# A bidirectional recurrence scan: joined output and state products, transposes in place of products, and a new order of blocks

## The edit

The values, inputs and keys are all turned to token rows by TensorE transposes of 128x128; before, values and inputs were turned by products with an identity, two per `j`. For that, the values of a chunk are first copied on GpSimd to a buffer that holds both directions (`set_values`), and the scaled inputs are written to such a buffer (`BF`). `forward` handles both groups in one call: the four transposes, at level 1 the turn of the values, and then both half products. The outputs' and the state's products with the same right side become one product with 64 rows in and 128 out, for the values (`outputs_and_state_values`) and for the solved part (`outputs_and_state_solved`); `outputs_old` comes between them, at level 2. As outputs and state now lie in different halves of a bank for each `h`, `take_state` adds and `take_outputs` takes them in two operations of 64 partitions where one of 128 was. `couplings` is two operations, and the inverse is announced to TensorE behind it.

```diff
 def quads(out, lhs, rhs, js, start=lambda j: True, stop=lambda j: True, once=False):
     for j in js:
-        for d in range(2):
-            for h in range(2):
-                ins = M.matmul(out(j, d, h), lhs(j, d, h), rhs(j, d, h), start=start(j), stop=stop(j))
+        for a in range(2):
+            for b in range(2):
+                d, h = (b, a) if once else (a, b)
+                ins = M.matmul(out(j, d, h), lhs(j, d, h), rhs(j, d, h), start=start(j) and (h == 0 or not once),
+                               stop=stop(j) and (h == 1 or not once))
...
+        def turn(source, bank):
             for j in ALL:
-                ins = M.transpose(VALUE_BANK[:, P * j:P * j + P], KFT[i % 2][:, j].rearrange("p d t -> p (d t)"), ident)
+                ins = M.transpose(bank[:, P * j:P * j + P], source[:, j].rearrange("p d t -> p (d t)"), ident)
             ins.then_inc(tok_done.sem, 1)
-        def turn_by_product(i, bank, source):
-            for j in ALL:
-                for d in range(2):
-                    ins = M.matmul(bank[HALF[d], P * j:P * j + P], source(d)[:, j, chunk_at(d, i)], ident,
-                                   start=True, stop=True)
-            ins.then_inc(tok_done.sem, 1)
-        def forward(s, i, lv):
-            pe.wait_ge(x_ready)
+        def forward(i, lv):
+            for s in range(2):
+                pe.wait_ge(x_ready)
+                for j in of(s):
+                    M.transpose(psum[2 * s + j % 2][:, 256:384], X[:, j, :, :].rearrange("p h t -> p (h t)"), ident)
             if lv == 1:
-                pe.wait_ge(nt_ready)
-            for j in of(s):
-                M.transpose(psum[2 * s + j % 2][:, 256:384], X[:, j, :, :].rearrange("p h t -> p (h t)"), ident)
-            quads(lambda j, d, h: psum[2 * s + d][HALF[h], 64 * (j % 2):64 * (j % 2) + 64],
-                  lambda j, d, h: NTS[i % 2][HALF[d], s, h, j % 2, 0, :], lambda j, d, h: X[HALF[d], j, h, :], of(s))\
-                .then_inc(p_done.sem, 1)
+                if i:
+                    pe.wait_ge(tok_read, 2)
+                pe.wait_ge(values_set)
+                turn(VF, VALUE_BANK)
+            for s in range(2):
+                quads(lambda j, d, h: psum[2 * s + d][HALF[h], 64 * (j % 2):64 * (j % 2) + 64],
+                      lambda j, d, h: NT[HALF[d], s, h, j % 2, :], lambda j, d, h: X[HALF[d], j, h, :], of(s))\
+                    .then_inc(p_done.sem, 1)
...
+        both = lambda j, d, h: psum[6 + d][:, 256 * h + 64 * j:256 * h + 64 * j + 64]
+        def outputs_and_state_values(i):
+            quads(both, lambda j, d, h: YK[HALF[d], j, 4 * h:4 * h + 2, :].rearrange("p b t -> p (b t)"), value(i), ALL,
+                  start=lambda j: j == 0, stop=never, once=True).then_inc(values_in.sem, 1)
+        def outputs_and_state_solved(i):
+            pe.wait_ge(keys_read)
+            quads(both, lambda j, d, h: YB[i % 2][HALF[d], j, 2 * h:2 * h + 2, :].rearrange("p b t -> p (b t)"), solved,
+                  ALL, start=never, stop=lambda j: j == 3, once=True).then_inc(out_done.sem, 1)
...
         for i in range(NCH):
-            forward(0, i, 1)
-            if i:
-                pe.wait_ge(tok_read, 2)
-            turn_by_product(i, VALUE_BANK, lambda d: vT)
-            forward(1, i, 1)
+            forward(i, 1)
             pe.wait_ge(tok_read)
             if i:
-                outputs_old(i - 1)
+                outputs_and_state_values(i - 1)
             step(i, 0, 1)
             if i:
                 solve(i - 1)
             step(i, 1, 1)
-            forward(0, i, 2)
-            forward(1, i, 2)
+            forward(i, 2)
             if i:
-                outputs_values(i - 1)
+                outputs_old(i - 1)
             step(i, 0, 2)
-            if i:
-                state_values(i - 1)
             step(i, 1, 2)
-            forward(0, i, 3)
-            forward(1, i, 3)
+            forward(i, 3)
...
             scores_k(i)
             step(i, 0, 3)
-            if i:
-                state_solved(i - 1)
             step(i, 1, 3)
-            forward(0, i, 4)
-            forward(1, i, 4)
+            forward(i, 4)
             if i:
-                outputs_solved(i - 1)
+                outputs_and_state_solved(i - 1)
...
         def couplings(i, s):
-            V.tensor_tensor(NTS[i % 2][:, s].rearrange("p h j a t -> p h j (a t)"),
-                            pair(s, 0, 256).rearrange("p h (j c) -> p h j c", j=2),
-                            order_mask.unsqueeze(1).unsqueeze(1).to_broadcast([P, 2, 2, P]), ALU.mult).then_inc(nt_ready.sem, 1)
+            src = pair(s, 0, 256).rearrange("p h (j a t) -> p h j a t", j=2, a=2)
+            mask = lambda a: order_mask[:, RC * a:RC * a + RC].unsqueeze(1).unsqueeze(1).to_broadcast([P, 2, 2, RC])
+            V.tensor_tensor(NT[:, s], src[:, :, :, 0, :], mask(0), ALU.mult)
+            V.tensor_tensor(YB[i % 2][:, 2 * s:2 * s + 2, 1:3, :].rearrange("p j h t -> p h j t"), src[:, :, :, 1, :],
+                            mask(1), ALU.mult).then_inc(x_ready.sem, 1)
...
         def take_state(i):
             dve.wait_ge(out_done)
-            link(dve, dve_step, V.tensor_tensor(ST.rearrange("p d j v -> p d (j v)"), ST.rearrange("p d j v -> p d (j v)"),
-                                                pair(3, 256, 256), ALU.add))
+            old = ST.rearrange("p d j v -> p d (j v)")
+            for h in range(2):
+                ins = V.tensor_tensor(old[HALF[h]], old[HALF[h]], pair(3, 256 * h, 256)[HALF[h]], ALU.add)
+            link(dve, dve_step, ins)
...
         def take_outputs(i):
             for d in range(2):
-                n, out = chunk_of(d, i), psum[6 + d][:, 0:256].rearrange("p (j v) -> p j v", j=4)
+                n = chunk_of(d, i)
+                for h in range(2):
+                    out = psum[6 + d][HALF[1 - h], 256 * h:256 * h + 256].rearrange("p (j v) -> p j v", j=4)
+                    kept = yacc[HALF[1 - h], n]
...
     def rwkv_pool(pool):
+        def set_values(i):
+            for d in range(2):
+                ins = G.tensor_copy(VF[:, :, d, :], vT[:, :, chunk_at(d, i)])
+            ins.then_inc(values_set.sem, 1)
```

More of the change, by code:

```diff
@@ L1227, in build @@
     KR = [ring[q][:, :].rearrange("p (d j a t) -> p d j a t", d=2, j=4, a=2) for q in range(2)]
-    NTS = [ring[2 + q][:, :].rearrange("p (s h j a t) -> p s h j a t", s=2, h=2, j=2, a=2) for q in range(2)]
+    YB = [ring[2 + q][:, :].rearrange("p (j b t) -> p j b t", j=4, b=4) for q in range(2)]
     XP = [[scan_a.take(512).rearrange("p (b k c) -> p b k c", b=2, k=2) for _ in range(2)] for _ in range(2)]
-    SC1 = scan_a.take(1024).rearrange("p (h j a t) -> p h j a t", h=2, j=4, a=2)
+    YK = scan_a.take(1536).rearrange("p (j b t) -> p j b t", j=4, b=6)
+    NT = scan_a.take(512).rearrange("p (s h j t) -> p s h j t", s=2, h=2, j=2)
     X = scan_a.take(512).rearrange("p (j h t) -> p j h t", j=4, h=2)
[L1232 to L1235, removed]
+    RS = scan_a.take(512).rearrange("p (a j v) -> p a j v", a=2, j=4)
+    VT = [scan_a.take(512).rearrange("p (j h v) -> p j h v", j=4, h=2) for _ in range(2)]
+    by_direction = lambda t: t.rearrange("p j (d t) -> p j d t", d=2)
+    BF = [scan_b.take(512).rearrange("p (j d t) -> p j d t", j=4, d=2), by_direction(GT[0][:, :, 0:P])]
+    VF = by_direction(GT[1][:, :, P:2 * P])
     KFT = [scan_b.take(512).rearrange("p (j d t) -> p j d t", j=4, d=2) for _ in range(2)]
@@ L1243, in build @@
     grams_ready, x_filled = signal("grams_ready"), signal("inverse_filled")
-    x_ready, nt_ready, xt_last = signal("inverse_ready"), signal("couplings_ready"), signal("turned_inverse_last")
+    x_ready, xt_last = signal("inverse_ready"), signal("turned_inverse_last")
     p_done, p_ready, dx_done = signal("half_product_done"), signal("half_product_ready"), signal("step_done")
     scores_done, scores_read, tok_done = signal("scores_done"), signal("scores_read"), signal("tokens_done")
-    tok_read, keys_read, values_in = signal("tokens_read"), signal("keys_read"), signal("right_side_values_done")
+    tok_read, keys_read, values_in = signal("tokens_read"), signal("keys_read"), signal("values_term_done")
     rhs_done, rhs_ready, sa_done, sa_ready = signal("rhs_done"), signal("rhs_ready"), signal("sa_done"), signal("sa_ready")
     out_done, state_ready = signal("outputs_done"), signal("state_ready")
+    values_set = signal("values_set")
     def chunk_of(d, i):
@@ L1262, in build, with quads @@
     VALUE_BANK, INPUT_BANK = psum[6], psum[7]
-    def quads(out, lhs, rhs, js, start=lambda j: True, stop=lambda j: True):
+    def quads(out, lhs, rhs, js, start=lambda j: True, stop=lambda j: True, once=False):
         for j in js:
-            for d in range(2):
-                for h in range(2):
-                    ins = M.matmul(out(j, d, h), lhs(j, d, h), rhs(j, d, h), start=start(j), stop=stop(j))
+            for a in range(2):
[3 more added lines that the diff above has]
```

(117 more changed lines are left out.)

## The computation

```python
def rwkv7_scan(r, w, k, v, kk, b, s0):
    dt = r.dtype
    def step(s, inp):
        r_t, w_t, k_t, v_t, kk_t, b_t = inp
        sa = jnp.einsum('bhvk,bhk->bhv', s, kk_t)
        s = s * w_t[:, :, None, :] - sa[..., None] * b_t[:, :, None, :] + v_t[..., None] * k_t[:, :, None, :]
        return s, jnp.einsum('bhvk,bhk->bhv', s, r_t)
    xs = tuple(jnp.moveaxis(u.astype(jnp.float32), 1, 0) for u in (r, w, k, v, kk, b))
    s, ys = lax.scan(step, s0, xs)
    return jnp.moveaxis(ys, 0, 1).astype(dt), s
...
    for d in range(2):
        s0 = jnp.zeros((bn, B_HEADS, B_HEAD, B_HEAD), jnp.float32)
        y_c, s_c = rwkv7_scan(*rwkv_dir_inputs(prep_c, d), s0)
        y_l, _ = rwkv7_scan(*rwkv_dir_inputs(prep_l, d), s_c)
```

## Where the time went without the edit

| | us |
|---|---|
| median of three runs | 3153.53 (3150.5 to 3157.37) |
| the profiled execution's own time | 3165.54 |
| its span | 3163.8 |
| scan's products, first to last start | 359.2 to 630.1 |

### Its profile

How to read it: one execution, slowest core, us unless ns; L and a number is a source line. 1 busy time by engine, 2 the same in 40 slices (tenths; PEclk the granted TensorE clock), 3 DMA queues, 4 the chain that set the end, 5 groups by cost and what they waited for, 6 DMA issues and landing times. The chain is left out here.

```text
span 3163.8 us, 64297 instructions
## 1 busy us (share of the span) xinstructions
PE 2936.0 (93%) x27902; PEld 2405.8 (76%) x27902; DVE 1892.8 (60%) x3068; ACT 1143.9 (36%) x2054; POOL 390.9 (12%) x276
## 2 busy tenths in 40 slices
PE   6999799979999999999979999989988999988998
PEld 4777577768788877787767887877777787877787
DVE  3134655576555552473678986357768655776854
ACT  4111444444111121243554443245353425445242
POOL 1332000224334300342001000010000000000000
PEclk9999899989999999999999999989988999997999
DMA  8652000021121211121002222322101222210222
GB/s 315 258 213 81 2 4 5 5 99 54 53 66 60 66 60 60 58 67 47 1 21 74 93 93 87 106 74 80 48 4 48 88 93 69 74 36 3 74 87 80
DMA packets 62741, 229.88 MB, mean 73 GB/s; under 512 B 7457, under 2 KB 7969, under 8 KB 62241
## 3 DMA queue, kind: packets, MB, share of 16 engines
q1 hardware_dynamic: 62496, 226.26, 21.1%
HBM read 224.14 MB, written 2.10 MB: 72 GB/s over the span
## 5 line engine op out<-in xcount | busy, mean ns | idle before, releaser
L2720 DVE SCALAR_TENSOR_TENSOR x_all<-arena,vec,x_all 128x512 f32<-128x512 f32 x240 | 180.0, 750 | 10.4 <-ACT arena L2842 3.2
L371 PE MATMUL bank<-h_high_ffn,w_high_ffn 128*128 128x256 f32 (+1 forms) x656 | 169.2, 340 | 7.0 <-ACT arena L1940 7.0
L371 PE MATMUL bank<-h_low,w_high_ffn 128*128 128x256 f32 (+1 forms) x656 | 168.7, 338 | 0.0
L371 PE MATMUL bank<-h_high_ffn,ring_low 128*128 128x256 f32 (+1 forms) x656 | 167.2, 335 | 0.0
L1990 DVE SCALAR_TENSOR_TENSOR bank<-arena,vec,bank 128x512 f32<-128x512 f32 (+1 forms) x220 | 150.2, 701 | 25.5 <-DVE bank L1988 0.2
L2107 DVE SCALAR_TENSOR_TENSOR arena<-arena,vec 128x512 f32<-128x512 f32 x176 | 132.3, 752 | 21.9 <-ACT arena L2067 16.4
L371 PE MATMUL bank<-h_high_b,w_high_b 128*128 128x512 f32 x320 | 131.2, 410 | 13.8 <-DVE ring_low L2054 7.9
L371 PE MATMUL bank<-h_high_d,w_high_d 128*128 128x512 f32 x336 | 136.1, 405 | 4.3 <-ACT arena L2847 4.3
L371 PEld LDWEIGHTS bank<-h_high_ffn,w_high_ffn 128*128 128x128 f32 x656 | 123.3, 188 | 20.5 <-issue 7.3
L371 PEld LDWEIGHTS bank<-h_low,w_high_ffn 128*128 128x128 f32 x656 | 125.2, 191 | 13.7
L371 PEld LDWEIGHTS bank<-h_high_ffn,ring_low 128*128 128x128 f32 x656 | 123.7, 189 | 14.2
(11 more groups left out here) (615 smaller groups left out, 7630.4 us busy)
## 6 DMA issues: line engine op xcount, KB each, us to landing
arena<-in_ada_w_dram SPq DMA_DIRECT2D x96, 512.0 KB, 6.1
ring<-in_ffn_up_dram SPq DMA_DIRECT2D x88, 512.0 KB, 3.3
ring<-in_d_branch_dram SPq DMA_DIRECT2D x56, 512.0 KB, 3.3
ring<-in_ffn_down_dram SPq DMA_DIRECT2D x48, 512.0 KB, 3.3
ring<-in_d_in_dram SPq DMA_DIRECT2D x32, 512.0 KB, 3.4
ring<-in_ab_in_dram SPq DMA_DIRECT2D x19, 512.0 KB, 7.3
ring<-in_c_in_dram SPq DMA_DIRECT2D x17, 512.0 KB, 3.4
ring<-in_d_join_dram SPq DMA_DIRECT2D x16, 512.0 KB, 3.3
```

The lines of the kernel that those rows point to most:

```text
L371: ins = M.matmul(bank_of(tile % 2 if pair is None else pair, seg), w[:, at], x(k, seg), start=first, stop=last)
L2720: ins = V.scalar_tensor_tensor(y, halves2(cpad[i][:, tap:tap + LAT]), w, y, ALU.mult, ALU.add)
```

## Expected

The prediction took TensorE and the levels' round trip to bind the scan together. Its terms summed to about 0.4 us a chunk lost, 5 us in all, giving 3158 us, between 3138 and 3172.

## On the chip

Run time went up by 0.76%.

| | before | after |
|---|---|---|
| median, us | 3153.53 | 3176.20 |
| all runs, us | 3147.05 to 3161.72 | 3168.82 to 3184.86 |
| the profiled execution's own time, us | 3165.54 | 3170.07 |
| its span, us | 3163.8 | 3167.7 |

The changed kernel is slower. Its time stands to that of before as 1.0076, with a 95% interval of 1.0054 to 1.0097, which is 17 to 31 us. The scan is therefore compared by itself: from the first to the last start of its products it took 270.9 us before (359.2 to 630.1) and takes 289.6 after (355.1 to 644.7), 18.7 us more.

What follows compares the result with a forecast made beforehand.

Steps and rivals of the forecast that it cites:

- each fills the room of two: Joined products in the scan: claimed not to be cheaper than the products they join; no size given.
- The turns: Turning inputs and values by transposes, 0.66 us where 1.09 was: two turns give back 0.86 us a chunk.
- The order: Both groups turned first: group 0's ScalarE copy starts some 0.4 us later; levels 2 and 4 lose 0.3, level 5 0.25.
- the quicker turn: Level 1: values turned by transposes, 0.66 us where 1.09 was; with it taken off, still 0.1 us lost.
- level 3, where a product was taken out: Level 3 of a chunk, overfull with TensorE work: gains 0.5 us.
- fewer changes between transposes and products: TensorE in the levels: turning both groups first saves some changes; gaps at pairs of transposes 0.37 and 0.39 us.
- VectorE's outputs: Between chunks: four operations of 0.41 us in place of two, 0.82 us more, of which about 0.5 shows.
- The sum: All terms over the scan: about 0.4 us a chunk lost, 5 us in all.
- The strongest way to the other side: Levels bound by TensorE's work, not the round trip: about 1.3 us a chunk off, about 3138 us; faster given 0.29.

## Looking back

### Why the prediction was wrong

The forecast was a loss of 5 us, to 3158 us with a range up to 3172; the kernel took 3176.20, a loss of 22.7 us. The direction was right, the size was not. All times by chunk below are of one of the scan's 12 chunks of 64 tokens.

- **The main cause: the joined products.** The prediction held that they are not cheaper, since "each fills the room of two". That step failed: they are about twice as dear as what they join. The 32 records of a joined product follow one another every 56 ns in the mean ((2.00 - 0.27) / 31, with 0.27 us for one record), two such products in a chunk; split into 64x64 blocks the same work is 64 records every 14 ns ((1.11 - 0.22) / 63). With the two products split, and nothing else changed, a chunk came down from 23.95 to 22.16 us, where it had been 22.38, and the kernel from 1.0076 to 0.9995 of the time before. The joined products stand on the levels' path. At level 1 the product starts only when the values are copied, and both `step` calls wait behind it: the level went from 4.56 to 5.71 us, and with the products split it took 4.76. At level 4 ScalarE's copies hide about 1 us of it and not 2: the level went from 3.28 to 4.29 us, and with the products split it took 3.29. Foretold for the two levels were losses of 0.1 and 0.3.
- **Why they are dear.** With 32 moving columns in place of 64, which leaves half of the result out, the product at level 4 took 1.98 us in place of 2.00, so the moving columns do not set its pace. Its loads differ: one of 128 columns took 188 ns against 134 for 64, so 64 more columns are 54 ns more. Record by record, the products and loads of the joined shape start in pairs, 7 ns apart, with one pair every 112 ns; those of 64x64 start in fours, one four every 58 ns. The room was counted in blocks of the array; a joined product has half as many loads, but each holds twice the columns, and two start together where four did. At level 4 the joined product holds TensorE 1.11 us longer than the split one. This pace makes 0.86 us of that (16 x 54 ns). The other 0.25 us lies where the shape changes: 148 ns from the last start ahead of the product to its first, and 202 ns from its last start to the first of `step`, where fours follow one another with 38 ns between.

  By the Trainium skill, page TensorE: Matmul & The Clock Gate, section LDWEIGHTS, a load takes the columns over 1.2 in ns, whatever the rows. The difference of 54 ns agrees with that (64 / 1.2 is 53). Each of the two loads took 81 ns more than it, though, and the transposes' loads of 128 columns took 140 ns, so width alone does not tell a load's time. The Trainium skill's page TensorEngine Tiling (Array Packing), section Tiling Modes, counts four independent tiles at 64x64 and two at 64x128. An estimate from both pages is then 107 / 2 = 53 ns a load for the joined shape and 53 / 4 = 13 for the small one, and the traces agree with 56 and 14.

  That the loads set the pace, and not another cost of the wider shape, is argued and not shown: no run changed the one without the other.
- **A row of before had the price.** The page of before lists loads of 128x128 at 188 to 191 ns in other stages. The trace of before has 134 for the scan's 64x64 and, just ahead of the scan, at line 1189, 48 loads of the joined shape, 64x128; the median of that line's loads is 187 ns. The prediction read matmul rows only.
- **The turns.** Foretold was 0.86 us a chunk. With the joined products split and the old order, a chunk took 21.56 us against 22.38 before: what is left of the change, the turns with the additions on VectorE and GpSimd and the moved products among it, gains 0.82 us. That kernel took 0.9975 of the time before. The turns were not run alone, so that the two numbers lie close is no test of them.
- **The order.** Foretold was that with both groups turned first the copies on ScalarE come later. That was to cost 0.3 us each at levels 2 and 4, 0.25 at level 5 and, as the values' copy goes ahead of both `step` calls, 0.1 at level 1 with 0.43 for the quicker turn already taken off, so some 0.53 without; level 3, where a product was taken out, was to gain 0.5. At level 1 this held: it took 5.71 us against 5.13 with the old order put back, and 4.76 against 4.22 with the products split, 0.58 and 0.54 for the order. Behind level 5 the order cost 0.06 and 0.20. The waits agree: TensorE waits 0.97 us a chunk for the values' copy at level 1 and 0.48 for ScalarE's copies at level 5, 13.1 us in nine chunks; with the old order alone put back it has no such wait. At levels 2 and 4 it failed. Level 2 lost 0.26, near the forecast, but with the old order put back it still took 3.32 us (3.38 with the products split too), against 3.43 after and 3.17 before: the order makes 0.1 us or less of that loss, where the rest comes from was not tried, and the agreement is luck. At level 4 the order costs nothing: 4.48 us with the old one, 4.29 with the new. Level 3 gained 0.77, of which the order gives 0.19. The net cost is 0.37 us a chunk with the joined products and 0.60 without, less than the waits. That fewer changes between transposes and products give the time back, as foretold, is argued and was not run alone.
- **VectorE's outputs.** Foretold was that about 0.5 us of the longer taking of the outputs shows. TensorE waited 0.5 us a chunk for it (5.0 us, ten times), and the stretch from level 5 to the next level 1 was not longer for it, 7.46 us after 7.53; the quicker turns there, 1.09 us in place of 0.66 and 1.09, can pay for it.
- **The sum.** From 22.38 us a chunk: 0.82 gained by the rest, 0.60 lost by the order, 1.79 lost by the joined products, gives the measured 23.95. It must, as each term is the difference of two of these kernels; taken the other way about, the joined products lose 2.02 and the order 0.37. Without the joined products' term it is a gain of 0.22 us a chunk, where a loss of 0.4 was foretold: the rest of the forecast stood some 0.6 too high, which hid a third of the missing 1.79. With the products split, level 4 lost 0.01 us where 0.3 was foretold, and level 3 gained 0.76 where 0.5 was. The prediction's own terms add up to 0.52 us a chunk, 6 us in all, and not to its 0.4 and 5, which is small beside the miss.
- **The strongest way to the other side,** 3138 us if levels were bound by TensorE's work alone, did not come. Even with the joined products and the order undone the gain was a quarter of a per cent.

### What to carry to other kernels

Joining two small products into one with a wider weight block halves the instructions, not the weight columns, and here two blocks started together where four had: price the new shape by the pace of its records, not by the blocks that it fills. Look for a product's load of that shape anywhere in the old trace, since the scan's own rows need not have it; here a stage just ahead of the scan did. And when a change bundles several moves, undo them one by one: here the bundle lost 0.8% though a part of it gains 0.25%.

### What was not expected of the hardware

Halving the moving columns of a 64-row, 128-column product from 64 to 32 changed nothing: 2.00 and 1.98 us for 32 records. And the chunks of the kernels with joined products repeat to 0.02 us (23.93 to 23.95, and 23.57 to 23.59 with the old order), while they ranged from 21.84 to 22.83 us before and from 21.79 to 22.59 with the products split. In the kernel before TensorE shows waits that nothing in the profile ended, as the waits view between 400 and 620 us lists them:

```profile
PE bank L1269 <- issue: 4.8, 17, 0.5
...
PE bank L1308 <- issue: 1.0, 1, 1.0
```

The kernel after has none of these, nor has the one with the old order alone put back; with the products split there are 1.8 us of them, with both undone 1.1. They stand where the products are split into more instructions, but whether they come from that was not tried. TensorE's wait for VectorE's updates went the other way: 1.2 us before, and 8.1 to 9.5 in the kernel after and its three variants (split, old order, both), so neither the joined products nor the order brought it.
